# A norm folded into the feed-forward before it, small loads on SyncE, the router's rows turned earlier, and the doubling to 32 by 64-row tiles

**Profiler page.** How to read it: one execution, slowest core, us unless ns; L and a number is a source line. 1 busy time by engine, 2 the same in 40 slices (tenths; PEclk the granted TensorE clock), 3 DMA queues, 4 the chain that set the end, 5 groups by cost and what they waited for, 6 DMA issues and landing times. The chain is left out here.

```text
span 3304.8 us, 48067 instructions
## 1 busy us (share of the span) xinstructions
PE 3222.3 (98%) x20197; PEld 1894.0 (57%) x20197; DVE 1356.1 (41%) x2470; ACT 575.1 (17%) x1311; POOL 168.9 (5%) x157
## 2 busy tenths in 40 slices
PE   8999999999999999999999999999999999999999
PEld 7845686784568577675684586774433333333333
DVE  6643375764456535623565246232221121212122
ACT  1113310111321033221111232130200000000000
POOL 0001000000000002300001104010100000000000
PEclk9999999999999999989999999699999999999999
DMA  7442045344324440123343411133699999899993
GB/s 289 183 157 103 29 176 204 122 171 183 124 88 173 153 176 23 65 110 149 153 177 142 188 51 63 53 134 118 248 393 393 399 395 393 354 392 396 398 397 140
DMA packets 81046, 665.61 MB, mean 201 GB/s; under 512 B 10529, under 2 KB 11169, under 8 KB 14017
## 3 DMA queue, kind: packets, MB, share of 16 engines
q1 hardware_dynamic: 76320, 651.27, 50.5%
q10 hardware_dynamic: 4512, 11.27, 0.9%
HBM read 661.45 MB, written 1.05 MB: 200 GB/s over the span
## 5 line engine op out<-in xcount | busy, mean ns | idle before, releaser
L4059 PE MATMUL psum<-ring,arena 128*32 128x512 f32 x5376 | 587.8, 593 | 0.0
L823 PE MATMUL psum<-ring,arena 128*128 128x256 f32 x1760 | 406.6, 379 | 1.7 <-DVE arena L1008 1.7
L4059 PEld LDWEIGHTS psum<-ring,arena 128*32 128x32 f32 x5376 | 172.7, 110 | 389.1 <-issue 388.2
L823 PEld LDWEIGHTS psum<-ring,arena 128*128 128x128 f32 x1760 | 330.1, 190 | 46.3 <-DVE arena L1008 3.7
L823 PE MATMUL psum<-ring,xT_norm 128*128 128x256 f32 x1320 | 304.7, 381 | 1.7 <-DMA ring<-in_ffn_w 1.3
L4091 PE MATMUL psum<-ring,arena 128*32 128x512 f32 x2688 | 293.6, 592 | 0.7 <-DVE arena L4223 0.7
L823 PEld LDWEIGHTS psum<-ring,xT_norm 128*128 128x128 f32 x1320 | 251.0, 191 | 37.9 <-issue 2.3
L947 DVE TENSOR_TENSOR ring<-ring 128x1024 f32<-128x1024 f32 x220 | 268.1, 1220 | 8.0 <-DMA ring<-in_ffn_w 3.1
L853 PE MATMUL psum<-ring,arena 128*128 128x512 f32 x440 | 206.6, 592 | 0.0
L4219 DVE TENSOR_TENSOR arena<-arena,psum 128x256 f32<-128x256 f32 x84 | 35.6, 423 | 410.9 <-ACT arena L4193 410.9
L4091 PEld LDWEIGHTS psum<-ring,arena 128*32 128x32 f32 x2688 | 88.4, 110 | 200.3 <-issue 191.0
(11 more groups left out here) (590 smaller groups left out, 3569.4 us busy)
## 6 DMA issues: line engine op xcount, KB each, us to landing
ring<-in_moe_w SPq DMA_DIRECT2D x340, 1024.0 KB, 7.2
ring<-in_ffn_w SPq DMA_DIRECT2D x50, 2048.0 KB, 7.9
ring<-in_ffn_w SPq DMA_DIRECT2D x65, 1024.0 KB, 4.9
ring<-in_merge_w SPq DMA_DIRECT2D x16, 2048.0 KB, 8.7
ring<-in_feat_w SPq DMA_DIRECT2D x12, 2048.0 KB, 8.6
ring<-in_ev_in_w SPq DMA_DIRECT2D x4, 2048.0 KB, 8.7
ring<-in_od_in_w SPq DMA_DIRECT2D x4, 2048.0 KB, 9.4
ring<-in_merge_w SPq DMA_DIRECT2D x8, 1024.0 KB, 11.8
```

The source lines that it names most:

```text
L823: last = pe.matmul(psum[:, bank, 0:GROUP], a[:, k, :], w[:, k, :], start=(fresh and k == 0), stop=(k == KT // 2 - 1), skip_group_check=True)
L4059: last = pe.matmul(psum[part(j), r, :], xg[:, u.i, u.group // GROUPS, r * P + BLOCK * j:r * P + BLOCK * (j + 1)], m[:, j, :], start=(u.i = ...
```

**Starting point.**

| what | value |
|---|---|
| median of 3 runs | 3290.78 us (3280.35 to 3308.2) |
| the profiled execution's own time | 3306.64 us |
| its span | 3304.8 us |
| TensorE busy | 3222.3 us (98%) |
| VectorE busy | 1356.1 us (41%) |
| ScalarE busy | 575.1 us (17%) |
| DMA, mean over the span | 201 GB/s (393 to 399 in most slices of the mixture) |
| mean granted clock of TensorE | 0.981 |
| the same in 1156 to 1164 us, and in 1164 to 1180 us (around the final norm) | 0.61, 0.87 |
| the final norm's two scalings on VectorE, together | 2.48 us |
| each of its two squares on ScalarE | 1.06 us |
| first turned copy of the next head on ScalarE, after eight small DMA issues | 1167.55 us |
| logits taken from PSUM in the mixture | 2322.31 us |

**Task.**

```python
def rmsnorm(x, g):
    xf = x.astype(jnp.float32)
    y = xf * lax.rsqrt(jnp.mean(xf * xf, axis=-1, keepdims=True) + NORM_EPS)
    return (y * g.astype(jnp.float32)).astype(x.dtype)
...
        x = x + 0.5 * swiglu_ffn(x, ffn2_norm[i], ffn2_w_gate[i], ffn2_w_up[i], ffn2_w_down[i])
    return rmsnorm(x, final_norm)
...
    for i in range(DEPTH):
        u = rms_norm(h, norm_mix_g[i])
        z = u @ w_in[i]
...
        o_a, v_first = rwkv7_branch(...)
        o_b = mla_branch(...)
        o_c = gdn_branch(z_gdn, gdn_conv_w[i], gdn_a_log[i], gdn_dt_bias[i], gdn_norm_g[i])
...
        h = h + merged @ w_out[i]
        u2 = rms_norm(h, norm_ffn_g[i])
        if i % 2 == 0:
            f = swiglu(u2, ffn_wg[i // 2], ffn_wu[i // 2], ffn_wd[i // 2])
        else:
            f = moe_swiglu(...)
```

**Modification.** Four things. (1) `final_norm` goes: the last feed-forward of the first block makes x times the gain on VectorE (`normed`) and sums the squares of both x and that product, from which one root gives both reciprocal roots; `Head` of layer 0 scales `normed` by the second, and `prog.x` is written by ScalarE later in that phase. (2) Small loads after the first ones are issued by SyncE. (3) The doubling to 32 uses two 64-row tiles in place of four 32-row ones: 32 passes for the first product after one seed matmul, 32 for the second, with 32x32 block transposes by VectorE between and after; the gate columns that stood inside the products stand after them. (4) The join before the mixture turns its first rows (`Exit`), the mixture turns the last ones (`Entry`), the router works on rows that are not scaled, and the logits are scaled by the reciprocal root; the scaled rows are made by ScalarE.

The diff, cut to its core:

```diff
         if name not in self.loads:
             self.loads[name] = self.ctx.enter_context(self.nc.semaphore(f"loaded_{name}")), 0
         loaded, count = self.loads[name]
-        (queue or self.nc.scalar).dma_start(dst, src).then_inc(loaded, 16)
+        (queue or self.queue).dma_start(dst, src).then_inc(loaded, 16)
         self.loads[name] = loaded, count + 16
...
 
-    def __init__(self, prog, ph, xn, gain, scaled=True):
+    def __init__(self, prog, ph, xn, gain, scaled=True, rows=None, rstd=None):
         self.prog, self.xn, self.gain, self.scaled = prog, xn, gain, scaled
+        self.rows, self.rstd = (prog.x, prog.rstd) if rows is None else (rows, rstd)
         self.piece_scaled, self.turned = ph.semaphore("piece_scaled"), ph.semaphore("turned")
...
             for j in range(4):
                 for b in range(TB):
                     c = slice(j * S, (j + 1) * S)
-                    dve.tensor_scalar(self.xn[:, b, c], prog.x[:, b, c], prog.rstd[:, b:b + 1], None, ALU.mult)\
+                    dve.tensor_scalar(self.xn[:, b, c], self.rows[:, b, c], self.rstd[:, b:b + 1], None, ALU.mult)\
                        .then_inc(self.piece_scaled, 1)
...
            .then_inc(self.mean_ready, 1)
         dve.wait_ge(self.rooted, 1)
         dve.reciprocal(prog.rstd, prog.mean).then_inc(self.rstd_ready, 1)
+
+
+class TwoNorms:
+
+
+    def __init__(self, prog, ph, junk, order, gain, rows):
+        self.prog, self.junk, self.order, self.gain, self.rows = prog, junk, order, gain, rows
+        self.added, self.squared = ph.semaphore("added"), ph.semaphore("squared")
+        self.gained, self.gained_squared = ph.semaphore("gained"), ph.semaphore("gained_squared")
+        self.means_ready, self.rooted, self.rstds_ready = (ph.semaphore(n) for n in ("means_ready", "rooted", "rstds_ready"))
+
+    def on_scalar(self, act):
+        prog = self.prog
+        act.activation(prog.warm, prog.ident[:, 0:1], ACT.Sqrt)
+        for i, (b, n) in enumerate(self.order):
+            act.wait_ge(self.added, i + 1)
+            if i:
+                act.wait_ge(self.squared, i)
+            act.activation(self.junk[:, 0, :], prog.x[:, b, n * BANK:(n + 1) * BANK], ACT.Square, scale=float(D ** -0.5),
+                           accum_out=prog.ssq[:, b, n:n + 1]).then_inc(self.squared, 1)
+            act.wait_ge(self.gained, i + 1)
+            if i:
+                act.wait_ge(self.gained_squared, i)
+            act.activation(self.junk[:, 1, :], self.rows[:, b, n * BANK:(n + 1) * BANK], ACT.Square, scale=float(D ** -0.5),
+                           accum_out=prog.gained_ssq[:, b, n:n + 1]).then_inc(self.gained_squared, 1)
+        act.wait_ge(self.means_ready, 3)
+        act.activation(prog.two_rstds, prog.two_means, ACT.Sqrt).then_inc(self.rooted, 1)
+
+    def gain_on_vector(self, dve, i):
+        b, n = self.order[i]
+        cols = slice(n * BANK, (n + 1) * BANK)
+        dve.wait_ge(self.added, i + 1)
+        dve.tensor_tensor(self.rows[:, b, cols], self.prog.x[:, b, cols], self.gain[:, cols], ALU.mult).then_inc(self.gained, 1)
+
+    def means_on_vector(self, dve):
+
+
+        prog = self.prog
+        first, both = prog.two_means[:, 0:2], prog.two_means[:, 2:4]
+        dve.wait_ge(self.squared, 4)
+        dve.scalar_tensor_tensor(first, prog.ssq[:, :, 0], EPS, prog.ssq[:, :, 1], ALU.add, ALU.add).then_inc(self.means_ready, 1)
+        dve.wait_ge(self.means_ready, 1)
+        dve.wait_ge(self.gained_squared, 3)
+        dve.scalar_tensor_tensor(both, first, EPS, prog.gained_ssq[:, :, 1], ALU.mult, ALU.add).then_inc(self.means_ready, 1)
+        dve.wait_ge(self.means_ready, 2)
+        dve.wait_ge(self.gained_squared, 4)
+        dve.tensor_tensor(both, both, prog.gained_ssq[:, :, 0], ALU.add).then_inc(self.means_ready, 1)
+        dve.wait_ge(self.rooted, 1)
+        dve.reciprocal(prog.two_rstds, prog.two_rstds).then_inc(self.rstds_ready, 1)
 
...
             wait_acc("P3")
             dve.wait_ge(settled, 5)
             add(0, 1, acc("P3")).then_inc(tail.added, 1)
+            if last_norm:
+                prog.wait_load(dve, "final_norm")
+                tail.gain_on_vector(dve, 0)
+                tail.gain_on_vector(dve, 1)
             wait_acc("P7")
             dve.tensor_tensor(v_wide, acc("P7"), u2_wide, ALU.add).then_inc(settled, 1)
             dve.wait_ge(settled, 6)
             add(1, 1, v_wide).then_inc(tail.added, 1)
             add(1, 0, v_wide).then_inc(settled, 1)
+            if last_norm:
+                tail.gain_on_vector(dve, 2)
             wait_acc("P4")
             dve.wait_ge(settled, 7)
             add(1, 0, acc("P4"), -factor).then_inc(tail.added, 1)
-            if then == "norm":
-                tail.on_vector(dve)
+            if last_norm:
+                tail.gain_on_vector(dve, 3)
+                tail.means_on_vector(dve)
...
 
-            def first_to_32(c, between=()):
+            def first_to_32(c):
 
                 pe.wait_ge(part_ready, 8 * c + 8)
                 pe.wait_ge(turned_copied, 4 * c + 4)
+                out = psum[:, row_bank[c][0], :]
+                pe.matmul(out, ident, spread(ident32.unsqueeze(1), 16, 32), start=True, stop=False, skip_group_check=True)
                 for j in range(16):
-                    if j in between:
-                        fill(1)
-                    for i, rows in enumerate(rows_32):
-                        last = pe.matmul(psum[rows, row_bank[c][i], j * 32:(j + 1) * 32], part[c][rows, j, :], x[rows, 16 * c + j, rows],
-                                         start=True, stop=True)
+                    for rows in rows_64:
+                        last = pe.matmul(out[rows, j * 32:(j + 1) * 32], x[rows, 16 * c + j, rows], part[c][rows, j, :], start=False,
+                                         stop=True, skip_group_check=True)
                         if j == 15:
                             last.then_inc(first_32, 1)
 
-            def second_to_32(c, between=()):
-
-                for by in range(2):
-                    pe.wait_ge(first_32_copied[by], 2 * c + 2)
+            def second_to_32(c):
+
+                pe.wait_ge(first_32_turned, c + 1)
                 for j in range(16):
-                    if j in between:
-                        fill(1)
-                    for i, rows in enumerate(rows_32):
-                        right = slice(32 * i + 16, 32 * i + 32)
-                        pe.matmul(by_32(psum[rows, row_bank[c][i], :])[:, 0, j, :], quarter[c][rows, j, :], x_t[rows, 16 * c + j, right],
-                                  start=True, stop=True)
-                    for i, rows in enumerate(rows_32):
-                        last = pe.matmul(by_32(psum[rows, row_bank[c][i], :])[:, 1, j, :], x_t[rows, 16 * c + j, rows],
-                                         quarter[c][rows, j, 0:16], start=True, stop=True)
+                    for rows in rows_64:
+                        last = pe.matmul(psum[rows, row_bank[c][1], j * 32:(j + 1) * 32], x_t[rows, 16 * c + j, rows],
+                                         quarter[c][rows, j, :], start=True, stop=True)
                         if j == 15:
                             last.then_inc(second_32, 1)
 
             def first_to_64(c):
 
-                for by in range(2):
-                    pe.wait_ge(joined_32[by], 4 * c + 4)
+                pe.wait_ge(joined_32[0], 4 * c + 4)
                 for j in range(16):
                     for blk in range(2):
                         r0, m = 64 * blk, 16 * c + j
@@ -2277,6 +2303,7 @@
 
             def second_to_64(c):
 
+                pe.wait_ge(joined_32[1], 4 * c + 4)
...
                 repeat_row(next(again), 1)
                 turn(q)
             fill(1)
-            first_to_32(0, (4, 8, 12))
-            fill(1)
+            first_to_32(0)
+            fill(2)
             repeat_row(next(again), 1)
-            second_to_32(0, (2, 5, 8, 11, 14))
-            fill(1)
+            second_to_32(0)
+            fill(2)
             repeat_row(next(again), 1)
-            fill(1)
+            fill(4)
             first_to_64(0)
-            fill(1)
+            fill(3)
             repeat_row(next(again), 1)
             second_to_64(0)
-            fill(2)
...
             g_u(0)
-            first_to_32(1, (8,))
+            first_to_32(1)
             fill(1)
             r_u(0, 2)
-            second_to_32(1, (4, 8, 12))
+            second_to_32(1)
+            fill(4)
             g_out(0)
...
 
-            def copy_first_32(c):
-                for i in range(2):
-                    act.wait_ge(first_32, 4 * c + i + 1)
-                    act.activation(quarter[c][rows_32[i]], by_16(psum[rows_32[i], row_bank[c][i], :]), ACT.Copy)\
-                       .then_inc(first_32_copied[0], 1)
-
             def join_32(c):
 
-                for i in range(4):
-                    top = slice(32 * i, 32 * i + 16)
-                    act.wait_ge(second_32, 4 * c + i + 1)
```

(88 more changed lines are left out.)

**Predicted.** TensorE, busy 98% of the span, was taken as the bound, so work removed and gaps shortened count: norm, loads, router and doublings sum to -14.5 us, the clock another -1.5 us, giving 3275 us, range 3258 to 3292.

**After the run.** Change in run time: -1.1%.

The changed kernel takes 3267.22 us at the median of 9 runs (3254.43 to 3275.06); the kernel before takes 3290.78 us (9 runs, 3280.35 to 3310.84). The ratio is 0.9892, with a 95% interval of 0.9868 to 0.9917: 1.1% faster, where the likeliest case of the prediction was 0.5% and 86% lay on "within 1%". The profiled executions are 3306.64 us before and 3268.03 us after, farther apart than the medians.

A forecast was written before the change was run, and what follows sets the result against it.

The forecast's parts named there:

- within 1%: Whole kernel: ends within 1% of the time before, chance 0.86; faster by over 1% 0.10, slower by over 1% 0.04.
- 14.5 us of work: Whole kernel: sum of the savings at final norm, small loads, router and the four doublings to 32, without the clock.
- The step that failed: the clock: TensorE's clock, read around the norm (0.61, then 0.87): shorter idle stretches keep it up longer, another -1.5 us.
- The doubling's work: Doubling to 32 in the recurrences: two sets of 64 passes on 64-row tiles save 1.7 us each, 7 us in four.
- the upper estimate: Doubling to 32: a 64-row pass with two tiles takes 35 ns at most, from 71 ns on one tile.
- The transposes on VectorE hide: Doubling to 32: VectorE's transposes hide behind the moved gate columns; if they outlast them, each doubling stalls by 4 us.
- The final norm and the queue: Boundary from last product to first feature product: -4 us for the norm, -0.5 us for small DMA issues on ScalarE.
- At the head of layer 1 the queue: Head of layer 1: another -0.5 us from the small loads.
- The router: Last projection to logits: half the transposes move into the join, row scaling leaves the path, no reciprocal wait; -2.5 us.
- Together norm, loads and router: Final norm, small loads in both layers and router: 7.5 us saved in all.

**Why the prediction was right and wrong.**

The kernel became 23.6 us faster at the median (3290.78 to 3267.22 us, ratio 0.9892, interval 0.9868 to 0.9917), where about 16 us was forecast. **The main cause is the doubling to 32 on 64-row tiles**, the step that makes 32x32 blocks of 16x16 ones in the inversions of the two recurrences: put on the kernel before by itself, it took the time to 3271.73 us (0.9931 of before, 0.9898 to 0.9963), and with it alone undone in the changed kernel the time was 3299.43 us, no different from before (0.9986, 0.9955 to 1.0018). It works in two ways. TensorE's granted clock no longer falls to 1.2 GHz in the recurrences, and the doubling costs less even at the same clock.

The runs of one kernel lie on a straight line of time against mean clock, so two kernels can be compared at one clock, 0.990. Before, timed 25 times, and the changed kernel are 34.0 us apart on the mean (3298.4 and 3264.4 us) and 13.8 us apart at 0.990 (3282.9 and 3269.1), where the forecast had 14.5 us of work. The rest, about 20 us, is the rise of the mean clock from 0.9846 to 0.9917, where the forecast had 1.5 us. For the doubling alone on the kernel before it is 26.7 us on the mean, of which the clock (0.9846 to 0.9902, at 2.9 us per 0.001) is 16 us and 10.5 us remain at 0.990.

- **The step that failed: the clock.** The prediction read TensorE's clock only around the final norm and gave it 1.5 us, from shorter idle stretches; the rest of its sum took the clock as given. The profile before had 82 us at half clock inside the recurrences (17.1 and 64.9), against 10.2 us in the last feed-forward with the final norm, and the clock row of its page showed it: 8 and 6 tenths in two slices. In the profiled executions the doubling to 32 decides it. With 64-row tiles there was none in the recurrences, in both layers of each of four kernels (changed, doubling alone, small loads back on ScalarE, 64-row products twice); with the 32-row products there were 10 to 65 us in every one of eight recurrences, in four kernels. Adding 32-row products to the changed kernel brought 27.3 and 23.9 us back and lowered the mean clock from 0.9917 to 0.9837. The 86% for "within 1%" was too sure. The average execution loses less than the profiled one: a rise from 0.9846 to 0.9902 means, by an estimate from these means, 37 us less at half clock in an execution, not 82.
- **What in the 32-row products lets the clock fall is not settled, but an idle moment stood at every fall.** The changed kernel still runs 320 passes on 32-row tiles in each recurrence, in the doubling to 64, at full clock; before there were 1,088. In the four kernels with 32-row products in the doubling to 32 the clock fell 15 times inside a recurrence. Each time it was within an idle moment of TensorE of 0.67 to 2.5 us in that doubling, or at most 1.0 us behind one; with 64-row tiles the longest idle moment in or just ahead of those products was 0.35 us. But every recurrence also holds one of 1.3 us earlier, ahead of other products, behind which the clock stayed full, and one of 0.69 us inside that doubling, in layer 0 of before, had no fall behind it. So neither small tiles nor an idle moment is enough by itself. No run kept the 32-row passes and took the idle moments away.
- **The doubling's work came out near its forecast or above it.** The forecast was 7 us for the four. It measured 10.5 us as the only change to the kernel before, and 7.8 us as the only one taken back in the changed kernel, both at a mean clock of 0.990 and each good to 1 to 3 us. The price of the new passes was not the error: 35 ns was the upper estimate, 32 ns was measured (64 in 2.06 us). What the old form cost was set low for one of its doublings, as the idle moments were left out: in the second doubling of layer 0 TensorE stood 2.0 and 0.6 us on "issue", waiting for nothing that the profile shows, on top of the 4.6 us counted.
- **The transposes on VectorE hide, as forecast.** The new block transposes between the products take 0.72 us, and 2.94 us for the four joins, and no wait of TensorE in the doubling names them.
- **The final norm and the queue: the sum was right, its parts were not.** Forecast were 4 us for the norm and 0.5 for the queue; the distance from last product to first feature product fell by 4.4 us, from 12.5 to 8.1. With the small loads back on ScalarE that start came 1.25 us later, so the queue had 1.25 of it and the norm itself 3.1. That the two add up to the forecast is luck. At the head of layer 1 the queue was priced at 0.5 us again, and with the loads back on ScalarE the start came 1.7 us later.
- **The router: right up to the logits, then the clock took half.** Forecast were 2.5 us less, with the transposes that move into the join counted. From the first product of the join to the logits it was 2.6 us less (138.7 to 136.1 us), but to the first gathering product only 1.3 us less (148.8 to 147.5 us). Behind the logits the profile after had 5.5 us at half clock and that of before 2.9.
- **Together norm, loads and router** make 3.3 to 6.0 us at equal clock: 6.0 by the kernel with the old doubling put back against before (3282.9 to 3276.9 us), 3.3 by the changed kernel against the doubling alone (3272.4 to 3269.1 us). Forecast were 7.5 us. Alone they changed the median by nothing that can be told, since runs differ by more through the clock.
- **Not parted:** issuing the 64-row products twice cost 26.2 us on the average, 18 us of work and the rest a clock of 0.9889. Its profile shows full clock in both recurrences, but was taken in its fastest execution (clock 0.995, the others down to 0.984), and where the half clock of the slower ones lay isn't on record. So a longer stretch of small passes may cost some clock in some runs too. The doubling alone, without the repeat, also had two of ten runs at 0.984.

**What to carry to other kernels.**

Read the granted clock by stage before summing durations, above all where tiny tiles run: a stage can be nearly all busy by the records and still be at 1.2 GHz (36.2 of 37 us at a clock of 0.53 in layer 1 of before), and there a change of tile shape is worth more than its passes. Look at the idle moments just ahead of each fall. Fewer, larger tiles with an extra transpose on an idle engine were the better form here. When runs spread by 1%, list time against mean clock for each run; a line through them shows gains of 6 us that the medians hide.

**What the runs showed that was not expected.**

- The spread of a kernel's runs is its clock: before's 25 runs go from 3320.84 us at 0.978 to 3283.00 us at 0.989, and the line leaves 1.8 us.
- 32-row passes on four tiles go at 12 ns each (64 in 0.75 us), 64-row passes on two tiles at 32 ns. The Trainium skill, "TensorE: Matmul & The Clock Gate", Part 1, gives about 25 ns as the least start-to-start distance. In these traces it holds for passes on one tile, which start 32 ns apart on a 32-row tile and 58 ns on a 64-row one, and not between tiles, where one pass starts 7 ns behind another.
- Many short instructions cost more than their passes: with 32-row products added (2,164 matmul records in a recurrence) TensorE stood 7.1 us on "issue" in the first one, with the 64-row products twice (1,653) 0.7 us.
- A block transpose of 128x512 from PSUM on VectorE takes 0.72 us, about what a 32x512 one takes (2.94 us for four).
- Eight small DMA issues hold ScalarE for 4.3 us; its first copy waited for them.
